# Six square buffers and one joined root for the RMS norms of an eight-core decoder step

### What does this kernel compute?

```python
def rms_norm(x, g):
    xf = x.astype(jnp.float32)
    y = xf * lax.rsqrt(jnp.mean(xf * xf, axis=-1, keepdims=True) + RMS_EPS)
    return (y * g.astype(jnp.float32)).astype(x.dtype)

def swiglu(x, w1, w3, w2):
    return (jax.nn.silu(x @ w1) * (x @ w3)) @ w2
...
    # layer 0: mixer = retention over chunks of 128 (4 heads, dk 256, dv 512);
    # layer 1: mixer = attention over a window of 128 with sinks (16 heads, 2 for k and v, d 64)
    for layer in range(DEPTH):
        hp = rms_norm(xp, norm_mix[layer])
        hs = rms_norm(xs, norm_mix[layer])
...
        xp = xp + yp
        xs = xs + ys
        xp = xp + swiglu(rms_norm(xp, norm_ffn[layer]), ffn_w1[layer], ffn_w3[layer], ffn_w2[layer])
        xs = xs + swiglu(rms_norm(xs, norm_ffn[layer]), ffn_w1[layer], ffn_w3[layer], ffn_w2[layer])
    y_prompt = rms_norm(xp, norm_final)
    y_sample = rms_norm(xs, norm_final)
```

### Which lines change?

The squares go to six buffers instead of two: the two of `sq`, and four that lie in `s1`, the tile where the feed-forward keeps the silu half of its gate. Before the squares of a norm that follows a feed-forward, ScalarE waits until that feed-forward's last gate is done. For tile 3 and the sample, in the norms `f0`, `m1`, `f1` and `fin`, the sums of both are put into five columns of one bank, one root chain runs over the five columns, then the roots of the tile and of the sample are spread one after the other into two banks, and VectorE multiplies first the tile and then the sample. The order table of all five queues is another one (only the end of TensorE's is shown).

```diff
--- before.py
+++ after.py
...
 ORDER = {
     "pe": (
...
-        "F1 C3 F2 C1 F1 C2 F2 C3 F2 C2 F4 C1 F1 C3 F4 C1 F1 C3 F4 C1 F1 C3 F3 C1 F1 C2 F1 C2 F1 C2 F1 C2 F1 C4 F2 C2 F1 C2 F1 C1 F115 "
...
+        "C7 F3 C1 F1 C4 F2 C4 F2 C1 F115 "
     ),
...
@@ -325,6 +326,11 @@
 L0_A = (3, 4)
 
 
+def joined(it):
+
+    return it[1] == S and it[0] != "m0"
+
+
 def build_program(handles=None, play=None):
     nc = bass.Bass("TRN2", target_bir_lowering=False)
 
@@ -386,7 +392,7 @@
         kT1 = sb("kT1", [128, 128 + TT], BF16)
         v1 = sb("v1", [128, 5, 2, 66], BF16)
         sq = sb("sq", [128, 2, TT], BF16)
-        nst = sb("nst", [128, 4, 16], F32)
+        nst = sb("nst", [128, 4, 20], F32)
         stat = sb("stat", [128, 6, 16], F32)
         gst = sb("gst", [128, 2, 16], F32)
         wl = [sb(f"wl{i}", [128, WSLOT], BF16) for i in range(NWL)]
@@ -436,6 +442,11 @@
                           ("KZ", [4, 256], BF16), ("gq", [1664], BF16)])
         G2 = layout(arG, [("uTs", [16, NS], BF16), ("xs", [KC, NS], F32), ("hs", [KC, NS], BF16), ("aT", [FH, NS], BF16),
                           ("s1", [2, NS], F32)])
+
+
+        s1h = AFF["s1"].bitcast(BF16)
+        sqs = [sq[:, i, :] for i in range(2)] + [s1h[:, i // 2, i % 2 * TT:(i % 2 + 1) * TT] for i in range(4)]
+        NSQ = len(sqs)
 
         assert A0["uT"].offset == UT_AT
 
@@ -673,7 +684,7 @@
         nlist = [it for it in NORMS if isinstance(it, tuple)]
         sqd = sig("squares", [it + (kc,) for it in nlist for kc in range(8)])
         sqm = sig("squares_summed", [it + (kc,) for it in nlist for kc in range(8)])
-        nrt = sig("norm_root", nlist)
+        nrt = sig("norm_root", [it for it in nlist if not joined(it)])
         nbc = sig("norm_root_spread", nlist)
         hn = sig("normed", [it + (kc,) for it in nlist for kc in range(8)])
         nf = [(n, f) for n in range(8) for f in range(NF)]
@@ -1155,24 +1166,33 @@
             q.wait_ge(cbd, 0)
             for it in NORMS:
                 if isinstance(it, tuple):
-                    n_ = NS if it[1] == S else TT
+                    if joined(it):
+                        continue
+                    two = it[1] == 3 and it[0] != "m0"
                     bk = bank_of(q, FR, ("nm",) + it, f_free)
                     i = nlist.index(it)
-                    for kc in range(KC):
-                        q.wait_ge(sqd, it + (kc,))
-                        for c in range(n_ // 128):
-                            ins = e.matmul(bk[:, c:c + 1], sq[:, kc % 2, c * 128:(c + 1) * 128], ones[:, 0:1], start=kc == 0 and c == 0,
-                                           stop=kc == KC - 1 and c == n_ // 128 - 1)
-                        ins.then_inc(*sqm(it + (kc,)))
-                        if kc % 2:
-                            yield
+                    for x in (it, (it[0], S)) if two else (it,):
+                        nch, c0 = (1, 4) if x != it else (1 if x[1] == S else 4, 0)
+                        for kc in range(KC):
+                            q.wait_ge(sqd, x + (kc,))
+                            s = (nlist.index(x) * KC + kc) % NSQ
+                            for c in range(nch):
+                                ins = e.matmul(bk[:, c0 + c:c0 + c + 1], sqs[s][:, c * 128:(c + 1) * 128], ones[:, 0:1],
+                                               start=kc == 0 and c0 + c == 0, stop=kc == KC - 1 and c == nch - 1 and (x != it or not two))
+                            ins.then_inc(*sqm(x + (kc,)))
+                            if kc % 2:
+                                yield
                     q.wait_ge(nrt, it)
                     q.wait_ge(cfd, 0)
-                    for c in range(n_ // 128):
-                        ins = e.matmul(bk[:, c * 128:(c + 1) * 128], nst[:, i % 4, 4 + c:5 + c].broadcast_to([128, 128]), ident_f,
-                                       start=c == 0, stop=c == n_ // 128 - 1)
-                    ins.then_inc(*nbc(it))
-                    yield
+                    for x in (it, (it[0], S)) if two else (it,):
+                        nch, c0 = (1, 4) if x != it else (1 if x[1] == S else 4, 0)
+                        if x != it:
+                            bk = bank_of(q, FR, ("nm",) + x, f_free)
+                        for c in range(nch):
+                            ins = e.matmul(bk[:, c * 128:(c + 1) * 128], nst[:, i % 4, 5 + c0 + c:6 + c0 + c].broadcast_to([128, 128]), ident_f,
+                                           start=c == 0, stop=c == nch - 1)
+                        ins.then_inc(*nbc(x))
+                        yield
                     continue
                 n = it
                 t, l = FFN[n]
@@ -1439,16 +1459,20 @@
         def act_ffn(q):
             e = q.e
             k_sq = []
-            for it in NORMS:
+            for j, it in enumerate(NORMS):
                 if isinstance(it, tuple):
                     n_ = NS if it[1] == S else TT
                     x = x_of(it)
+                    if j and not isinstance(NORMS[j - 1], tuple):
+                        n = NORMS[j - 1]
+                        q.wait_ge(gat, (n, NF - 1))
                     for kc in range(KC):
                         q.wait_ge(*x_ready(it, kc))
-                        if len(k_sq) >= 2:
-                            q.wait_ge(sqm, k_sq[-2])
+                        if len(k_sq) >= NSQ:
+                            q.wait_ge(sqm, k_sq[-NSQ])
+                        s = len(k_sq) % NSQ
                         k_sq.append(it + (kc,))
-                        e.activation(out=sq[:, kc % 2, :n_], in_=x[:, kc, :n_], func=AF.Square, bias=0.0, scale=1.0).then_inc(*sqd(it + (kc,)))
+                        e.activation(out=sqs[s][:, :n_], in_=x[:, kc, :n_], func=AF.Square, bias=0.0, scale=1.0).then_inc(*sqd(it + (kc,)))
                         yield
                     continue
                 n = it
@@ -1816,16 +1840,16 @@
             q.wait_ge(spd, 0)
             for it in NORMS:
                 if isinstance(it, tuple):
-                    n_ = NS if it[1] == S else TT
-                    nch = n_ // 128
+                    if joined(it):
+                        continue
+                    two = it[1] == 3 and it[0] != "m0"
+                    nch = 5 if two else 1 if it[1] == S else 4
                     late = it[0] != "m0"
-                    x = x_of(it)
-                    dst = x if it[0] == "fin" else hof(it[1], late)
                     i = nlist.index(it)
                     ns = nst[:, i % 4, :]
                     bk = banks[FR.bank[("nm",) + it]]
-                    q.wait_ge(sqm, it + (7,))
-                    v, y, s, m = (ns[:, c0:c0 + nch] for c0 in (0, 4, 8, 12))
+                    q.wait_ge(sqm, ((it[0], S) if two else it) + (7,))
+                    v, y, s, m = (ns[:, c0:c0 + nch] for c0 in (0, 5, 10, 15))
                     e.tensor_scalar(out=v, in0=bk[:, 0:nch], scalar1=1.0 / D, scalar2=EPS, op0=ALU.mult, op1=ALU.add).then_inc(*q.step())
                     k = q.n
                     yield
@@ -1851,11 +1875,16 @@
                             ins.then_inc(*q.step())
                             k = q.n
                         yield
-                    q.wait_ge(nbc, it)
-                    for kc in range(KC):
-                        e.scalar_tensor_tensor(out=dst[:, kc, :n_], in0=x[:, kc, :n_], scalar=gain(GAIN[it[0]], kc), in1=bk[:, :n_],
-                                               op0=ALU.mult, op1=ALU.mult).then_inc(*hn(it + (kc,)))
-                        yield
+                    for a in (it, (it[0], S)) if two else (it,):
+                        n_ = NS if a[1] == S else TT
+                        x = x_of(a)
+                        dst = x if a[0] == "fin" else hof(a[1], late)
+                        bk = banks[FR.bank[("nm",) + a]]
+                        q.wait_ge(nbc, a)
+                        for kc in range(KC):
+                            e.scalar_tensor_tensor(out=dst[:, kc, :n_], in0=x[:, kc, :n_], scalar=gain(GAIN[a[0]], kc), in1=bk[:, :n_],
+                                                   op0=ALU.mult, op1=ALU.mult).then_inc(*hn(a + (kc,)))
+                            yield
                     continue
                 n = it
                 t, l = FFN[n]
```

More of the change, by code:

```diff
@@ L38 @@
     "pe": (
[22 rows of a table removed]
[22 rows of a table added]
     ),
     "act": (
[13 rows of a table removed]
[14 rows of a table added]
     ),
     "dve": (
[23 rows of a table removed]
[23 rows of a table added]
     ),
     "pool": (
-        "X2 L9 F5 L20 G3 L3 G5 F2 G1 F13 G1 F2 G2 F3 G1 F7 G1 F3 G1 F5 G3 L1 G1 L4 G3 L1 G2 L1 G2 L1 G2 L1 G33 F1 G1 F2 G2 F2 G4 F2 G2 F2 G2 F3 G2 F2 G2 F3 G2 "
-        "F2 G2 F3 G2 F2 G2 F3 G2 F2 G2 F3 G2 F2 G2 F3 G2 F2 G2 F1 G161 X2 "
+        "X2 L9 F5 L20 G3 L3 G5 F2 G1 F25 G1 F1 G2 F3 G1 F1 G1 F1 G2 F2 G2 L3 G1 L2 G1 L1 G2 L2 G2 L1 G34 F2 G2 F3 G6 F2 G1 F2 G1 F3 G2 F2 G2 F3 G2 F2 G2 F3 G2 "
```

(1 more changed line is left out.)

### Where does the old version spend its time?

One profiled execution on the slowest core, in us unless ns is written; L12 is line 12 of the kernel. 1 busy time (PEld: TensorE's weight loads), 2 busy tenths in 40 slices (PEclk: granted clock), 3 DMA queues, 4 the chain that ended last, 5 costly groups with the idle time before them and its releaser, 6 DMA issues.

```text
span 2137.0 us, 38712 instructions; the slowest of 8 cores (2124.5 to 2137.0 us)
## 1 busy us (share of the span) xinstructions
PE 1978.0 (93%) x12058; PEld 968.7 (45%) x12058; DVE 1160.1 (54%) x2947; ACT 770.4 (36%) x1480; POOL 206.3 (10%) x385
## 2 busy tenths in 40 slices
PE   4689799998999999979999899999999999997996
PEld 2334344444444444434444344444555555454554
DVE  3546354664356656447556657655354665656223
ACT  1334232432245435324334334443122545542111
POOL 0100011011111122111111111111000000000000
PEclk9899899999999999989999999999999999998998
DMA  8986799888775889888565765666453233332332
GB/s 185 209 211 156 191 225 228 216 195 232 211 219 174 218 199 232 189 225 257 193 201 205 214 220 187 211 223 195 156 130 127 81 104 100 109 117 87 114 116 97
DMA packets 128645, 382.37 MB, mean 179 GB/s; under 512 B 19872, under 2 KB 21920, under 8 KB 128416
## 3 DMA queue, kind: packets, MB, share of 16 engines
q1 hardware_dynamic: 86128, 255.09, 36.2%
q0 software_dynamic: 42320, 124.80, 27.5%
HBM read 334.88 MB, written 104.60 MB: 206 GB/s over the span
## 4 chain that ended last, share of the span: by engine, by line
PE 82%; DVE 7%; issue 4%; DMA 4%; ACT 2%; SPq 1%; DVEq 0%; POOL 0%; ACTq 0%; POOLq 0%
PE pb L842 38%; PE pb L1207 13%; PE pb L893 10%; PE pb L904 5%; DVE hT L1856 2%; PE pb L1235 2%; PE pb L1233 2%; PE pb L1047 1%; PE pb L1032 1%; PE pb L935 1%; PE pb L1172 1%; PE pb L947 1%; DMA xT<-xTp 1%; PE pb L1198 1%; PE pb L1036 1%
## 5 line engine op out<-in xcount | busy, mean ns | idle before, releaser
L842 PE MATMUL pb<-hT,wf 128*128 128x512 bf16 x2816 | 649.0, 380 | 1.2 <-DVE arF L1882 0.6
L842 PEld LDWEIGHTS pb<-hT,wf 128*128 128x128 bf16 x2816 | 266.8, 98 | 303.6 <-issue 14.9
L1207 PE MATMUL pb<-arF,wf 128*128 128x512 bf16 x1408 | 324.8, 381 | 6.8 <-DMA wf<-wt 6.8
L893 PE MATMUL pb<-wl,hT 128*128 128x512 bf16 x1024 | 241.2, 384 | 1.4 <-DVE arL L1563 0.8
L1207 PEld LDWEIGHTS pb<-arF,wf 128*128 128x128 bf16 x1408 | 132.9, 98 | 158.2 <-issue 14.6
L842 PE MATMUL pb<-hT,wl 128*128 128x512 bf16 x800 | 192.8, 389 | 8.1 <-DVE arL L1557 2.6
L1887 DVE TENSOR_TENSOR xT<-pb,xT 128x512 f32<-128x512 f32 x128 | 88.5, 691 | 168.8 <-PE pb L1207 168.3
L1451 ACT ACTIVATE sq<-xT 128x512 bf16<-128x512 f32 x152 | 90.0, 624 | 211.0 <-PE pb L1164 94.9
L893 PEld LDWEIGHTS pb<-wl,hT 128*128 128x128 bf16 x1024 | 97.9, 99 | 114.9 <-issue 11.9
L1376 ACT ACTIVATE arL<-pb,arL 128x256 bf16<-128x256 f32 (+1 forms) x256 | 98.5, 469 | 113.2 <-DVE arL L1714 108.4
L1921 DVE SCALAR_TENSOR_TENSOR arG<-arG,pb 128x512 f32<-128x512 f32 x128 | 87.8, 686 | 69.5 <-PE pb L1235 68.5
(11 more groups left out here) (197 smaller groups left out, 2405.9 us busy)
## 6 DMA issues: line engine op xcount, KB each, us to landing
wl<-wbd SPq DMA_DIRECT2D x123, 512.0 KB, 5.6
wf<-wbd SPq DMA_DIRECT2D x120, 512.0 KB, 4.2
wf<-wbd SPq DMA_DIRECT2D x96, 352.0 KB, 3.5
arG<-st_in POOLq DMA_DIRECT2D x128, 256.0 KB, 4.4
srs<-arG POOLq DMA_DIRECT2D x128, 256.0 KB, 4.2
wl<-wt POOLq DMA_DIRECT2D x41, 512.0 KB, 9.0
wbd<-wl SPq DMA_DIRECT2D x41, 512.0 KB, 10.0
wf<-wt POOLq DMA_DIRECT2D x40, 512.0 KB, 10.2
```

Source lines behind the costliest of these rows:

```text
L842: ins = e.matmul(bk[:, :n], unit[:, kc, cols], h[:, kc, :n], start=kc == 0, stop=kc == KC - 1)
L893: ins = e.matmul(bk[:, :], src[:, kc, c0:c0 + 128], unit[:, kc % 4, :], start=kc == 0, stop=kc == KC - 1)
L1207: ins = e.matmul(bk[:, :], unit[:, f, :], AFF["aT"][:, f, :], start=f == 0, stop=f == FH - 1)
```

### What were the times without the change?

| | |
|---|---|
| time, median of 3 runs | 2139.48 us (2135.86 to 2141.53) |
| the profiled execution's own time | 2138.01 us |
| its span, slowest core (core 2) | 2137.0 us; the other cores 2124.5 to 2130.5 us |
| mean granted TensorE clock of the cores | 0.968 to 0.971 |
| busy: PE, DVE, ACT, POOL | 1978.0 us (93%), 1160.1 us (54%), 770.4 us (36%), 206.3 us (10%) |
| chain that ended last | PE 82%, DVE 7%, issue 4%, DMA 4%, ACT 2% |

### What happened to the run time?

The kernel now needs 0.98% less time.

The kernel after takes 2118.4 us (median; 2117.45 to 2121.53) against 2140.51 us, a ratio of 0.9902 (95% interval 0.989 to 0.9914): 22 us by the medians, 1.0%, faster. The span of the slowest core went from 2137.0 to 2116.4 us. The page's head and the row of busy times show the same work in less time (TensorE was busy 1978.0 us before).

A forecast was written before the change was run, and what follows sets the result against it. TensorE, busy 93% of the span, was taken as the bound, with gains only where norms leave it empty. End 3, last feed-forward 3, layer-0 entry 1, square waits 7, order -2: 12 us, so 2128 us, range 2114 to 2143.

The forecast's parts named there:

- The new order may place waits badly, minus 2 us.: In the other streams: 2 us taken off the gain because a new instruction order may place waits badly there.
- the 66.8 us: TensorE's waits, 34.5 us for squares from ScalarE and 32.3 us for roots from VectorE: 3.1% of the span.
- The square waits shrink by a third, 7 us.: The remaining square waits, over many short stops, shrink by a third of what the two holes leave, about 7 us.
- the two holes: TensorE's 3.2 us gap before the sample's products at the end, and its 15.2 us stop before the last feed-forward.
- At the end joining takes out 3.2 us, and the sample's squares and the earlier squares of the tile cancel.: Behind the last tile: joining removes 3.2 us; waiting for the sample's squares and running the tile's earlier about cancel.
- The first group of the last feed-forward ends 3 us earlier.: At the last feed-forward's entry, a 15.2 us hole: started on the tile's products, the first group ends 3 us earlier.
- The layer-0 entry, 1 us.: At the layer-0 entry, where other streams can fill in, the change gains 1 us.
- The rival, "the new order loses 20 us and ends at 2148".: All five queues reshuffled: TensorE stands behind unready projections or attention steps, 20 us in all, 2148 us; chance of slower 0.18.

### Why was the prediction right in sign and range and too small in size?

The prediction was 2128 us (2114 to 2143), 12 us faster; measured are 2118.4 us, 22 us under the time of before in the same comparison. **The main cause:** the new order and the six buffers together. Up to the last attention step TensorE waits 7.3 us less before the sums of squares (31.6 to 24.3, mean of the cores) and 6.6 us less before work outside the norms (80.8 to 74.2), and this stretch gives 12.6 of the 19.0 us by which the mean span fell. All of it is there at the end of the fifth feed-forward (13.6 us), before any norm with a joined root. With the order alone undone, the kernel takes 1.0063 of the time before instead of 0.9902; it loses 18 us on the kernel before between the fifth feed-forward and the last attention step, where the joined root does not fit the old order. Before any joint norm, at the end of the fifth feed-forward, six buffers reach 1516.4 and 1523.0 us in the old order (two kernels, same steps so far) and 1502.8 in the new. With the buffers alone cut back to two, and 27 of ScalarE's steps moved so that it could run, it takes 1.0124. With the six buffers alone, in the old order, it takes 0.9993. A new order for two buffers, or without the joined root, was not measured, so the share of the order alone stays open.

- **"The new order may place waits badly, minus 2 us."** This is the step that failed, in sign and in size. It was charged as a cost to be feared, and it is the part without which the others gain nothing or lose: 6.6 us of the gain are waits outside the norms, which the 66.8 us named as all that the change can reach left out. In the old order six buffers save the same time before the sums (31.6 to 23.8 us), but TensorE then waits 6.0 us more elsewhere and 1.7 more for roots. The largest piece is TensorE's wait for casts of the sample's states, 3.6 us before and 8.1 with six buffers in the old order (mean of the cores); a fourth state buffer cut it to 4.9, and with it six square buffers were 0.30% faster than the same kernel with two. In the new order the waits outside the norms are 74 us, with six square buffers and with two; in the old one they are 80.8 and more. How the new order spreads its steps to get there, step by step, stays open.
- **"The square waits shrink by a third, 7 us."** The size was right (7.3 us up to the last attention step), but in part by luck. A third of what the two holes leave would be 9 us and not 7: of the 34.5 us of waits for squares some 7 lie in the holes. And that it stays in the time was not safe: in the old order 7.8 us less of these waits left 0.3.
- **"At the end joining takes out 3.2 us, and the sample's squares and the earlier squares of the tile cancel."** The end became 3.9 us shorter (23.1 to 19.2). The halves were put down wrongly. Joined alone, with two buffers, the end is 0.4 us shorter, since the root then waits for all sixteen squares: 7.4 us from the last residual to the root, 4.5 before. Six buffers alone give 2.5 us (23.1 to 20.6), and with them joining gives 1.5 more (to 19.1). The gap of 3.2 us between the tile's and the sample's products is closed by joining, but about half of it, with two buffers nearly all, is paid ahead of the root.
- **"The first group of the last feed-forward ends 3 us earlier."** Right: 3.1 us. The hole before it shrank by 6.3 us (15.2 to 8.9), but its 16 products took 8.61 us instead of 5.43. The first eight ended after 5.19 us instead of 3.62, since they now start while VectorE still makes their input, one chunk in 0.67 us (5.36 / 8). The next eight took another 3.42 us instead of 1.81, since the granted clock of TensorE, which had fallen to 0.5 in the hole, now stayed there through them. The whole feed-forward kept 2.4 us.
- **"The layer-0 entry, 1 us."** No gain shows: from FFN 4 to the last attention step the kernel after takes 431.1 us and the kernel before 430.1. In the old order the joined root costs 18 to 20 us there. With both parts in that order, 3.1 of the 18 us are waits for the sums and 9.7 are waits outside the norms: before the last attention VectorE stood idle 11.96 us until the sample's sums were done, the residual adds of the attention before it came only behind the joined root, and TensorE waited 6.5 us for them.
- **The rival, "the new order loses 20 us and ends at 2148".** The reverse came true: it is the old order, under the changed kernel, that ends 13 us above the time before.

The Trainium skill says on its page "PSUM — Partial Sum Buffer", under "Engine vs sequencer instructions", that the queues of ScalarE, VectorE and GpSimd are strict FIFO. The trace agrees: with both parts in the old order, the 16 output products of an attention had ended at 1761.01 us (1755.17 + 5.84), but VectorE added them to the residual only at 1767.09, behind the joined root, for whose sums it had stood idle 11.96 us.

### What carries over to other kernels?

In a kernel whose engines run fixed interleaved sequences, a wait that is taken away is not yet time: the engine arrives earlier at the next fixed place and waits there, so the order has to be made anew for the new waits, and a change and its order are to be judged as one. Before a saving is added to the sum, look at what the engine meets next and whether that could be ready earlier. Joining two dependent chains takes one chain out and puts the later input in front of the first consumer; it pays where the inputs of both are made ahead, here by the extra buffers.

### What was not expected of the hardware?

TensorE starts slowly after a hole, also after the shorter one. The rows give the granted clock around the entry of the last feed-forward, first of the kernel before, then of the kernel after (columns: busy us of PE, PEld, DVE, ACT, POOL with counts, PEclk, DMA share, GB/s).

```profile
1953.10:1958.10 5.00, 0.55 (x9) 0.46 (x9) 3.64 (x14) 1.23 (x4) 0.00 (x0) 1.00 0.57 213
1958.30:1971.80 13.50, 6.70 (x27) 3.96 (x26) 8.91 (x26) 1.52 (x6) 0.00 (x0) 0.50 0.00 1
1972.00:1978.90 6.90, 6.90 (x57) 4.11 (x56) 1.66 (x3) 2.69 (x4) 0.00 (x0) 1.00 0.01 2
```

```profile
1939.50:1943.50 4.00, 1.51 (x12) 0.94 (x12) 2.63 (x8) 2.23 (x9) 0.00 (x0) 1.00 0.70 263
1943.70:1957.10 13.40, 10.72 (x30) 4.71 (x31) 8.37 (x23) 1.88 (x2) 0.00 (x0) 0.50 0.00 0
1957.30:1966.00 8.70, 8.70 (x67) 4.91 (x66) 1.76 (x5) 1.75 (x4) 0.00 (x0) 1.00 0.30 104
```

In both kernels the clock fell from 1 (2.4 GHz) to 0.5 (1.2 GHz) in the hole, after a stretch in which TensorE had little to do, and came back only behind the first products. In the kernel before these begin at 1968.23, and 3.6 us of them lie at the lower clock; in the kernel after they begin at 1948.35, and 8.8 us do. So the time that the shorter hole saves is in part given back. How much of it is the clock is seen in the first eight products and the next eight, the first paced by VectorE's chunks in the kernel after:

```profile
1968.23 3.62 PE L842 MATMUL pb<-hT,wf 128*128 128x512 bf16 x8
...
1948.35 5.19 PE L853 MATMUL pb<-hT,wf 128*128 128x512 bf16 x8 [0.58 <-DVE hT L1885]
```

The first row is of the kernel before, the second of the kernel after. The next eight end 1.81 us later before (5.43 - 3.62) and 3.42 us later after (8.61 - 5.19), though their input was complete on both sides (1947.46 + 5.36 = 1952.82 in the kernel after); what differs there is the granted clock.
